# Reordering the first loads and the first key group of a hybrid SSD and sparse-attention layer

### What does this kernel compute?

```python
h = jnp.einsum('bld,de->ble', x, w_in)                 # 1024 -> 5720 columns
z_s, xbc, dtr, q, k, v, z_a, qi, ki, wi = jnp.split(h, cuts, axis=-1)
...
s = jnp.einsum('bqhd,bld->bqhl', qi, ki_all) * IDX_DIM ** -0.5
score = jnp.einsum('bqh,bqhl->bql', wi * IDX_HEADS ** -0.5, jax.nn.relu(s))
top_val, top_idx = lax.top_k(score, k_sel)             # chunk-causal, 256 of 2048 keys
...                                                    # softmax attention over the chosen keys
y, ssm_new = ssd_scan(...)                             # chunked scan over conv + SiLU of xbc
mix = jnp.einsum('ble,ed->bld', jnp.concatenate([y_ssd, att], axis=-1), w_out)
h = ALPHA * x + mix                                    # then LayerNorm
```

### Which lines change?

The core's own x is loaded by both queues (pieces 0 and 2 by SyncE, 1 and 3 by ScalarE), ahead of the first `qi` weights, whose load moves behind the casts of `kdw`. The constant `c_after` gets a semaphore of its own and is loaded later, and the first key block's weights and the second slice of x are issued ahead of the store of `ki`. The group of `K` on the core's own cut comes before the first full slice of `kdw`, and VectorE's splits of x, the cached keys, the first scores and the cast of K's weights are placed anew around it.

```diff
@@ -155,10 +155,9 @@
     for q in range(4):
         group(block("qi", q), OWN_CUT)
     k0 = block("K", 0)
+    group(k0, OWN_CUT)
     for cut in PRE_CUTS:
         group(kdw, cut)
-        if cut == PRE_CUTS[0]:
-            group(k0, OWN_CUT)
         group(k0, cut)
 
 
@@ -371,6 +370,7 @@
             return KEYS[c0 // 512][:, :, c0 % 512:c0 % 512 + min(w, SEQ - c0)]
 
         c_in, par_in, dt_in, kc_in, pad_in = sem("c_in"), sem("par_in"), sem("dt_in"), sem("kc_in"), sem("pad_in")
+        after_in = sem("after_in")
         CUTS = [OWN_CUT] + PRE_CUTS
         NPIECE = KT // 2
         x_own_in = [sem(f"x_own_in{i}") for i in range(NPIECE)]
@@ -378,12 +378,12 @@
         x_in = [sem(f"x_in{i}") for i in range(len(CUTS))]
         x_hi = sem("x_hi")
         x_lo = [sem(f"x_lo{i}") for i in range(len(CUTS))]
-        ACT_LOADS, ACT_X = {0: (0, 1), 1: (3,)}, (1, 3)
-        X_PIECES = {(3, 0): [(1, 0), (1, 1)], (4, 0): [(1, 2)], (5, 0): [(1, 3)],
-                    (6, 1): [(2, 0)], (7, 1): [(2, 1)], (7, 2): [(2, 2)], (8, 1): [(2, 3)],
-                    (8, 2): [(3, 0)], (9, 1): [(3, 1)], (9, 2): [(3, 2)], (10, 1): [(3, 3)],
-                    (10, 2): [(4, 0), (4, 1)], (11, 1): [(4, 2)], (11, 2): [(4, 3)]}
-        CACHED_AFTER = 2
+        ACT_LOADS, ACT_X = {0: (0,), 1: (1, 3)}, (1, 3)
+        X_PIECES = {(4, 0): [(1, 0)], (5, 0): [(1, 1)], (5, 2): [(1, 2)], (6, 0): [(1, 3)],
+                    (6, 2): [(2, 0)], (7, 1): [(2, 1)], (7, 2): [(2, 2)], (8, 1): [(2, 3)],
+                    (8, 3): [(3, 0)], (9, 1): [(3, 1)], (9, 2): [(3, 2)], (10, 1): [(3, 3)],
+                    (10, 3): [(4, 0), (4, 1)], (11, 1): [(4, 2)], (11, 2): [(4, 3)]}
+        CACHED_AFTER = 4
         w_in = [[sem(f"w_in{s}{k}") for k in range(2)] for s in range(NSW + NSX)]
         w_hi_by_pool = sem("w_hi_by_pool")
         w_hi, w_lo = sem("w_hi"), sem("w_lo")
@@ -475,7 +475,7 @@
             return ORDER[at]
 
         def n_scores(i, second):
-            if i == kdw_groups[1]:
+            if i == qi_groups[-1] + 1:
                 return 4 if second else 0
             return 6 if i > kdw_groups[-1] else 4
 
@@ -489,7 +489,7 @@
                 if SLOTS[blk][1] is None:
                     high(blk)
                 elif by_act(blk):
-                    highs.setdefault(max(landed_by(blk), qi_groups[-1]), []).append(blk)
+                    highs.setdefault(max(landed_by(blk), qi_groups[2]), []).append(blk)
             waiting = []
             x_own()
             for i in ORDER:
@@ -517,6 +517,8 @@
                 if i in kdw_groups:
                     keep_keys(kdw_groups.index(i))
                     waiting = waiting + units[kdw_groups.index(i)]
+                for piece in X_PIECES.get((i, 3), ()):
+                    x_piece(*piece)
                 if i - 1 in kdw_groups:
                     rows(kdw_groups.index(i - 1))
                 n = conv_of.get(i)
@@ -583,8 +585,9 @@
                     c0, w = CUTS[k]
                     sp.dma_start(x_raw[:, :, c0:c0 + w], ins["x_T"][:, :, c0:c0 + w]).then_inc(x_in[k], 16)
                 for q in range(NPIECE):
-                    kk = slice(2 * q, 2 * q + 2)
-                    sp.dma_start(xo_raw[:, kk, :], ins["x_T"][:, kk, XO:TOK]).then_inc(x_own_in[q], 16)
+                    if q not in ACT_X:
+                        kk = slice(2 * q, 2 * q + 2)
+                        sp.dma_start(xo_raw[:, kk, :], ins["x_T"][:, kk, XO:TOK]).then_inc(x_own_in[q], 16)
                 load_w(2)
                 sp.dma_start(b.ident[:, :], ins["c_ident"]).then_inc(c_in, 16)
                 load_w(4)
@@ -594,11 +597,11 @@
                     if q not in ACT_X:
                         kk = slice(2 * q, 2 * q + 2)
                         sp.dma_start(x_raw[:, kk, c0:c0 + w], ins["x_T"][:, kk, c0:c0 + w]).then_inc(x_first_in[q], 16)
-                sp.dma_start(b.after[:, :], ins["c_after"]).then_inc(c_in, 16)
+                load_w(NSW + NSX)
+                load_x(2)
                 sp.wait_ge(evac, 1)
                 sp.dma_start(b.outs["ki"], kdw[0:ID, 0:OWNW]).then_inc(ki_st, 16)
-                load_w(NSW + NSX)
-                load_x(2)
+                sp.dma_start(b.after[:, :], ins["c_after"]).then_inc(after_in, 16)
                 sp.dma_start(b.par[:], ins["conv_par"]).then_inc(par_in, 16)
                 sp.dma_start(b.live[:, :], ins["c_live"]).then_inc(dt_in, 16)
                 for dst, src in ((b.dtb, "dt_bias"), (b.aneg, "a_log")):
@@ -675,7 +678,7 @@
                     c0, w = CUTS[k]
                     pe.wait_ge(evac, kdw_groups[k] + 1)
                     if k == 0:
-                        pe.wait_ge(c_in, 32)
+                        pe.wait_ge(c_in, 16)
                     wait(pe, dw_out, k)
                     for j, (t0, n) in enumerate(pieces(w, P)):
                         last = nc.tensor.transpose(PS[0:n, 6, j * NR:(j + 1) * NR], kdw[0:NR, t0:t0 + n],
@@ -706,6 +709,7 @@
                         return
 
                     pe.wait_ge(pre_v, 12)
+                    pe.wait_ge(after_in, 16)
                     n = PT * H
                     flat = b.a[:, 0:PT, :].rearrange("p t h -> p (t h)")
                     mm(PS[:, 6, 0:n], b.after[:, :], flat, start=True, stop=False)
@@ -761,6 +765,10 @@
                     slot = SLOTS[blk][0]
                     for early in ACT_LOADS.get(blk, ()):
                         load_first(early)
+                    if blk == 0:
+                        for q in ACT_X:
+                            kk = slice(2 * q, 2 * q + 2)
+                            act.dma_start(xo_raw[:, kk, :], ins["x_T"][:, kk, XO:TOK]).then_inc(x_own_in[q], 16)
                     if blk == 2:
                         c0, w = CUTS[1]
                         for q in ACT_X:
```

### What does the profiler show before the change?

The page is one execution under the profiler, slowest core; times in us unless marked ns, Lnnn a source line. Parts: engine busy times, 40 slices in busy tenths (PEclk is TensorE's granted clock), DMA queues, the critical chain, the costliest instruction groups (busy, mean ns, idle before and its releaser), DMA issues. The chain is left out here.

```text
span 845.7 us, 12059 instructions; the slowest of 8 cores (834.8 to 845.7 us)
## 1 busy us (share of the span) xinstructions
PE 755.5 (89%) x4652; PEld 658.8 (78%) x4652; DVE 620.8 (73%) x1038; ACT 358.9 (42%) x639; POOL 213.7 (25%) x145
## 2 busy tenths in 40 slices
PE   5789989999997997699899999699997999999893
PEld 4666677998886886578788988697886788778792
DVE  3689987999999999779987764345555776774454
ACT  3235453465365522433332222453336746465232
POOL 5310022102233356201101000286647700004002
PEclk9999999999999999799999999999899999999997
DMA  8910011213222337111101100284355000022621
GB/s 256 285 47 26 13 64 69 70 51 112 90 71 82 101 107 202 49 32 51 63 27 51 39 19 8 80 263 183 100 161 188 1 12 1 13 100 88 214 100 53
DMA packets 37705, 74.86 MB, mean 89 GB/s; under 512 B 5136, under 2 KB 16304, under 8 KB 35856
## 3 DMA queue, kind: packets, MB, share of 16 engines
q1 hardware_dynamic: 24032, 54.06, 20.3%
q10 hardware_dynamic: 13616, 20.04, 7.2%
HBM read 59.54 MB, written 14.54 MB: 88 GB/s over the span
## 5 line engine op out<-in xcount | busy, mean ns | idle before, releaser
L668 PE MATMUL PS<-x_xh,w_wh 128*128 128x512 f32 (+3 forms) x416 | 156.2, 375 | 14.2 <-ACT staged_st L882 5.4
L668 PE MATMUL PS<-x_xl,w_wh 128*128 128x512 f32 (+3 forms) x416 | 153.1, 368 | 0.0
L668 PE MATMUL PS<-x_xh,w_wl 128*128 128x512 f32 (+3 forms) x416 | 152.8, 367 | 0.0
L994 POOL TENSOR_TENSOR w_wl<-w_raw_w_raw,w_wh 128x512 fp32r<-128x512 f32 (+1 forms) x54 | 79.0, 1471 | 134.1 <-ACT w_wh L773 131.8
L668 PEld LDWEIGHTS PS<-x_xh,w_wh 128*128 128x128 f32 (+1 forms) x416 | 78.7, 189 | 28.7 <-issue 7.1
L1117 DVE TENSOR_SCALAR_CACHE_REDUCE spare_spare<-index_S,all_few 128x2048 bf16<-128x2048 f32 (+1 forms) x66 | 99.3, 1542 | 0.0
L668 PEld LDWEIGHTS PS<-x_xl,w_wh 128*128 128x128 f32 (+1 forms) x416 | 78.6, 189 | 13.9
L668 PEld LDWEIGHTS PS<-x_xh,w_wl 128*128 128x128 f32 (+1 forms) x416 | 78.9, 190 | 12.7
L930 ACT ACTIVATE PS<-index_S,all_few 128x1920 f32<-128x1920 f32 (+1 forms) x33 | 61.6, 1867 | 62.6 <-DVE all_few L1126 46.0
L1057 DVE SCALAR_TENSOR_TENSOR state_acc<-raw_raw,all_par,state_acc 128x512 f32<-128x512 f32 (+2 forms) x117 | 78.4, 670 | 4.2
L992 POOL CAST w_wh<-w_raw_w_raw 128x512 fp32r<-128x512 f32 x28 | 24.2, 864 | 212.2 <-DMA w_raw_w_raw<-in_w_cols 212.2
(11 more groups left out here) (361 smaller groups left out, 1908.5 us busy)
## 6 DMA issues: line engine op xcount, KB each, us to landing
w_raw_w_raw<-in_w_cols SPq DMA_DIRECT2D x50, 256.0 KB, 3.9
w_raw_w_raw<-in_w_cols SPq DMA_DIRECT2D x16, 512.0 KB, 4.0
out_raw_raw<-in_w_out SPq DMA_DIRECT2D x8, 1024.0 KB, 7.2
x_raw_x_raw<-in_x_T SPq DMA_DIRECT2D x2, 2048.0 KB, 13.4
raw_sp<-staged_st ACTq DMA_DIRECT2D x12, 256.0 KB, 2.4
raw_raw<-raw_sp ACTq DMA_DIRECT2D x8, 257.5 KB, 2.7
v_sp<-staged_st ACTq DMA_DIRECT2D x8, 256.0 KB, 2.0
k_raw_k_raw<-k_sp SPq DMA_DIRECT2D x2, 1024.0 KB, 9.1
```

The lines of the kernel that those rows point to most:

```text
L668: last = mm(PS[0:cols, i % 4, 0:w], weight_of(blk, a)[:, kt, 0:cols], x_of_tokens(x, kt, c0, w), start=(kt == 0 and n == 0), stop=(kt == K ...
L994: gp.tensor_tensor(weight_of(blk, 1)[:, kk, :], raw_part, high_part, ALU.subtract).then_inc(w_lo, 1)
```

### How long did it take before?

| | before |
|---|---|
| runs | 846.81, 849.96, 866.01 us; median 849.96 |
| the profiled execution | 847.54 us |
| its span on the slowest core (core 5) | 845.7 us; the cores from 834.8 to 845.7 |
| TensorE, VectorE busy | 755.5 us (89%), 620.8 us (73%) |
| ScalarE, GpSimd busy | 358.9 us (42%), 213.7 us (25%) |
| mean granted TensorE clock, core 5 | 0.969 |
| bytes moved | 74.86 MB, 89 GB/s over the span |

### Did it help?

Change in run time: +0.98%.

| | before | changed |
|---|---|---|
| runs (6 each) | 846.81 to 917.59 us; median 848.99 | 855.26 to 909.24 us; median 858.01 |
| ratio | | 1.0098 (95% interval 1.0068 to 1.0127) |
| profiled execution, its span | 847.54, 845.7 us | 856.86, 854.9 us (core 7) |
| mean span of the eight cores | 841.2 us | 848.6 us |
| TensorE, VectorE busy | 755.5, 620.8 us | 760.8, 622.5 us |

The kernel became 1.0% slower; 840 us had been forecast. (Executions in which one die ran at a lower clock count in the ranges and medians, and are left out of every ratio; in two of the experiments too few remained for one.)

What follows compares the result with a forecast made beforehand. The prediction took TensorE, short of operands in the first 50 us, as the bound there; 3.4 + 2 + 5 + 1 - 2.5 = about 9 us off near 848.4 gave about 840 us, range 834 to 848.

Steps and rivals of the forecast that it cites:

- The constant's stall of 3.4 us goes, whole: First 110 us: with its own semaphore for `c_after`, TensorE's 3.4 us wait for a constant disappears, whole, on its path.
- Without the stall the clock holds in the `qi` groups, about 1 us: Before 30.18 us: a `qi` group ran partly at granted clock 0.78; without the stall it holds, gaining about 1 us.
- Own x on two queues saves 2 us: Start: of TensorE's 10.3 us wait for own x, 3.9 are pieces queued on one queue; two queues save 2.
- K's own group fills the 5.0 us in which TensorE waits for the slice of x: At the first full slice of x: K's own group needs no new x and fills TensorE's wait, gaining 5 us.
- A new wait of 2.5 us for K's weights: At K's own group: its weights need a slot freed only after the first `qi` group, costing 2.5 us.
- the one way to a slower kernel that the forecast named: K's own group waits behind queued x; scores and selection slip some 18 us, ending near 868 us; chance 0.02.
- From 60 us on the same work follows, so an earlier start moves everything: From 60 us: TensorE and VectorE nearly full, same work behind, so the earlier start should carry to the end.

### Why was the prediction wrong?

The forecast was 840 us, from a gain of about 9 us in the first 50 us that everything behind would inherit. Measured were 858.01 us against 848.99 before, a ratio of 1.0098.

**The main cause of the loss is that the change moves three pieces of VectorE's splitting of x (one of the third slice, two of the fourth) from between two batches of scores to behind the keys.** With these put back, and all the rest of the change kept, the ratio was 0.9997 (0.9978 to 1.0016), and the last `kdw` group was done at 113.9 us and not at 120.9 (here and below: the start of ScalarE's copy that empties a group, mean of the eight cores). In the kernel before, moving them alone cost 5.5 us by that group. Between the batches, VectorE had been waiting anyway, by way of ScalarE, for TensorE; a split of 1.9 us was free there. Moved, it leaves an idle gap of 1.78 us and then stands, with another split, ahead of scores whose banks TensorE waits for. TensorE loses time twice by it, idle and at a lower clock. From where the first slice and K's own group are both done to the last `kdw` group, the changed kernel took 67.9 us and 61.2 with the splits put back; TensorE idled 8.7 us and 5.9, and its clock cost it, by an estimate (the length times what the granted clock lacks to 1.00), 5.8 us and 2.3.

Step by step:

- *The constant's stall of 3.4 us goes, whole.* Right, and kept: with the constant's own semaphore as the only edit the last `kdw` group is 4.3 us earlier than before. What it is worth at the end is not settled.
- *Without the stall the clock holds in the `qi` groups, about 1 us.* Right: from 22 to 32 us the granted clock was 0.83 on six of eight cores before, and 1.00 on seven of eight both in the changed kernel and with that one edit. With it the last `qi` group came 4.2 us earlier, 0.8 more than the stall.
- *Own x on two queues saves 2 us.* Wrong, and most likely in sign. VectorE had split the last piece of own x at 14.78 us instead of 15.15, but it began the second piece only at 11.32 instead of 7.09. TensorE waited 11.0 us for own x instead of 10.3 (mean of the cores 12.1 instead of 11.5). The first `qi` weights, issued behind it and behind the casts of `kdw`, were cast at 16.42 us, and TensorE waited 1.5 us for their low half, a wait that no kernel with the loads in their old place has. With the loads put back the last `qi` group came 1.4 to 1.6 us earlier, and the last `kdw` group 0.9 us earlier (splits put back too) to 2.0 us (splits left late). Two queues moved no more bytes: from 6.4 to 16.5 us the transfers were at a share of 0.96 before and 0.97 after. The Trainium skill ("DMA: Bandwidth & Descriptors", section "Issuing engines are not separate DMA queues") says that transfers started by different engines run on the same 16 DMA engines and interleave, and that only issue time is saved; the trace agrees.
- *K's own group fills the 5.0 us in which TensorE waits for the slice of x.* The wait went, the gain did not come. TensorE then waits for VectorE at the next place, the scores: 10.6 us up to 110 us when only the constant, this group and what was placed around it differ from before, and 3.7 with the constant as the only edit. Beside that kernel all this costs 2.3 us by the last `kdw` group; K's own group by itself was not measured. VectorE had the same work to do, and was no earlier with it: the first slice was split at 47.06 us in the changed kernel and at 44.81 before.
- *A new wait of 2.5 us for K's weights.* It did not come: K's own group was emptied at 35.96 us, 3.39 us after the last `qi` group. So the one way to a slower kernel that the forecast named, K's group waiting for its weights, is not what happened.
- *From 60 us on the same work follows, so an earlier start moves everything.* This is the step that failed worst. The work was the same, its order was not: the diff's table of splits changes entries for groups 8 and 10, which act between about 70 and 110 us, and the forecast read it as part of the start. It had also noted that VectorE was nearly full there (9.04 of 10 us) without asking what a changed order of VectorE's work would do.

The sum that was measured at the last `kdw` group, adding one part at a time: -4.3 (constant) + 2.3 (K's own group and what was placed around it) + 0.9 (loads) + 7.0 (splits) = +5.9 us. At the end the mean core is 7.4 us longer. The other 1.5 us lie behind that group; from the adding of the padding, behind the scores, to the end the kernels differ by up to 2.1 us (695.5 us before, 697.6 with the splits put back), and the cause of that stays open. Each part is read from one profiled execution, and the start alone varied by 1.7 us between two kernels that were equal up to there, so the 0.9 us of the loads is within that spread; the 7.0 us of the splits is not.

### What carries over to other kernels?

When two engines hand work back and forth, ask of each piece in the program order what its engine would otherwise be waiting for: a piece that fills a wait is free, and the same work one place later can cost more than its length, here 2.0 us for a piece of 1.9 and 3.5 us for two of 1.1, when they alone were moved. A gain on the engine that waits is kept only if the engine that it waits for is earlier too; compare landmarks of both, not the wait that went away. And cost every entry of a changed schedule, also those that act after the stretch that the change seems to be about.

### What did the runs show of the hardware?

VectorE's splits of x took longer while GpSimd worked. In the changed kernel the same two instructions of a split took 1.33 and 2.20 us when GpSimd subtracted K's weights beside them (31.05 to 34.04 us; the second ran on to 35.13), and 0.69 and 1.23 us while it did nothing (timeline of VectorE). The transfers do not tell the two apart: their share was 0.96 from 31.05 to 34.04 us and 1.00 from 37.51 to 39.38. The kernel before has the same: 1.08 and 2.17 us at 37.59 us, beside GpSimd's subtraction, and 0.69 and 1.23 at 34.68.

```profile
31.57 1.33 DVE L1033 CAST x_xh<-x_raw_x_raw 128x1024 fp32r<-128x1024 f32 x1
32.93 2.20 DVE L1035 TENSOR_TENSOR x_xl<-x_raw_x_raw,x_xh 128x1024 fp32r<-128x1024 f32 x1
...
37.51 0.69 DVE L1033 CAST x_xh<-x_raw_x_raw 128x1024 fp32r<-128x1024 f32 x1
38.24 1.23 DVE L1035 TENSOR_TENSOR x_xl<-x_raw_x_raw,x_xh 128x1024 fp32r<-128x1024 f32 x1
```

The Trainium skill ("GPSIMD Engine Reference", section "1. Specifications") says that GpSimd's interfaces to SBUF are shared with VectorE, with contention for VectorE's instructions in a two-port mode or with two inputs in SBUF; the trace agrees for the subtraction, and the cast suffers too (1.33 against 0.69 us).

After some stretches in which TensorE idled for part of the time its granted clock was 0.50 for some 3 us, the lower of its two levels (1.2 of 2.4 GHz): in the changed kernel at 66 us (0.50), after 1.81 us busy of 3, and at 114 us (0.51), after 1.22 of 3. It did not follow each time: in the kernel before TensorE was busy for 1.71 and 1.80 us of the two times 3 us from 81 to 87 us, and its clock stayed at 1.00.
